# Key projection of tiles 6 to 13 fed with two float32r halves of x made by casting and accumulating transfers

### What does this kernel compute?

```python
def trunk_layer(x, p, gla_s0, ...):
    hn = rmsnorm(x, w_pre_mix)
    z = hn @ w_in
    q_g, k_g, v_g, og_g, lr_g, q_s, k_s, v_s = jnp.split(z, split_points(), axis=-1)
    log_a = jax.nn.log_sigmoid(lr_g @ gla_gate_up + gla_gate_b) / GLA_GATE_NORM
    o_g, s_new = gla_recurrence(q_g, k_g, v_g, log_a, gla_s0)   # S = S * exp(G_last) + k^T v
    ...                                                          # sliding-window heads
    h = x + rmsnorm(concat(o_g, o_s) @ w_out, w_post_mix)
    f = rmsnorm(h, w_pre_ffn)
    h = h + rmsnorm((silu(f @ w_gate) * (f @ w_up)) @ w_down, w_post_ffn)
    return h + sigmoid(h @ w_ple_gate) * (p @ w_ple_proj), ...
```

### Which lines change?

For tiles 6 to 13 p1a makes three float32r products for each of the 8 blocks of channels, high x high, low x high and high x low, in place of one float32 matmul (which the trace shows as two). The plain load of x is gone for these tiles. In its place GpSimd issues a casting transfer of x to float32r (p1cast), ScalarE writes the negated high half into the buffer of the low one (p1neg), and GpSimd then issues a second, accumulating transfer of the same x onto it (p1acc), which leaves x minus its high half. The weights' halves klh and kll are made once, kll in klw's place after tile 5's projection. The first loads of p2 come one pass later and wait for the last key projection.

```diff
--- before.py
+++ after.py
@@ -194,6 +194,7 @@
 LEAD = 2
 
 XT_RING, XK_RING = 3, 4
+HALVED, XH_RING = 6, 3
 XT_BLOCKS = HB
 
 SPLITS = [("W", k) for k in range(KM)] + [("X", k) for k in range(KM)] + [("O", k) for k in (4, 5, 6, 7, 0, 1, 2, 3)] \
@@ -339,11 +340,16 @@
         if j < 2:
             continue
         if j + 3 < PRE:
-            add("p1load", j + 3)
+            if j + 3 < HALVED:
+                add("p1load", j + 3)
             add("p1loadk", j + 3)
-        if j == PRE - 2:
+        if j == PRE - 1:
             for i in range(XK_RING):
                 add("p2load", i)
+        if HALVED <= j + 3 < PRE:
+            add("p1cast", j + 3)
+        if HALVED <= j + 2 < PRE:
+            add("p1acc", j + 2)
         if j == 2:
             opening()
         else:
@@ -358,6 +364,8 @@
                 add("p1d", j - 2)
             if 0 <= j - 1 < PRE:
                 add("p1l", j - 1)
+            if HALVED <= j + 2 < PRE:
+                add("p1neg", j + 2)
         beside(3 * j)
         for i in range(UNITS_AT[j]):
             if j == PRE:
@@ -383,6 +391,11 @@
             add(*item)
         if j % 2 and j + 2 < PRE:
             add("p1rs", (j + 1) // 2)
+        if j in (HALVED - 4, HALVED - 3):
+            add("klhi", j + 4 - HALVED)
+        if j == HALVED - 2:
+            for h in range(2):
+                add("kllo", h)
         for item in after[1:]:
             add(*item)
     for spot in sorted(window):
@@ -604,6 +617,7 @@
         zr = region("z_region", ZN * N * 4 + 2 * NX * 4 + 4 * N * 4)
         z = zr("z", [P, ZN, N])
         zsk, zsv, og = zr("zsk", [P, NX]), zr("zsv", [P, NX]), zr("og", [P, 4, N])
+        xt_hi_og = zr("xt_hi_og", [P, KM * P], f32r, at_=(ZN * N + 2 * NX) * 4)
         kl_raw = zr("kl_raw", [P, KM, KL], at_=0)
         xn = zr("xn", [P, KM, NX])
         pj = zr("pj", [P, KM, N], at_=0)
@@ -626,7 +640,9 @@
         R_SIZE = nc.sbuf_bytes_remaining // 1024 * 1024
         r = region("r_region", R_SIZE)
         klw = r("klw", [P, KM, KL])
+        kll = r("kll", [P, KM, KL], f32r, at_=0)
         xt_raw = [r(f"xt_raw{s}", [P, KM * P]) for s in range(XT_RING)]
+        xt_lo = [r(f"xt_lo{s}", [P, KM * P], f32r, at_=KM * KL * 4 + s * KM * P * 4) for s in range(XT_RING)]
         xk_raw = [r(f"xk_raw{s}", [P, D_MODEL]) for s in range(2)]
         lr_s = [r(f"lr_s{s}", [P, 3, LR_PAD]) for s in range(2)]
         lr_t = [r(f"lr_t{s}", [3 * LR_PAD, P], f32r) for s in range(2)]
@@ -636,6 +652,9 @@
         la_l = [r(f"la_l{s}", [P, GK], f32r) for s in range(2)]
         tok_stat = [r(f"tok_stat{i}", [P, PRE]) for i in range(5)]
         ss, rt, um, rs1, rs2 = tok_stat
+        klh = r("klh", [P, KM, KL], f32r)
+        xt_hi = [r(f"xt_hi{s}", [P, KM * P], f32r) for s in range(XH_RING - 1)]
+        xt_hi.append(xt_hi_og)
         p1_end = r.used()
 
         qm = r("qm", [P, 2, 2, P], at_=0)
@@ -655,7 +674,7 @@
         ub = [r(f"ub{t}", [P, 2, DV]) for t in range(NT)]
         egend = [r(f"egend{t}", [P, 2, 1]) for t in range(NT)]
         S = [r(f"S{t}", [P, 2, 4 * DV]) for t in range(NT)]
-        assert r.used() <= R_SIZE - XK_RING * HALF * 4 and p1_end <= R_SIZE - XK_RING * HALF * 4
+        assert r.used() <= R_SIZE - XK_RING * HALF * 4
         xk2 = [r(f"xk2_{s}", [P, HALF], at_=R_SIZE - (XK_RING - s) * HALF * 4) for s in range(XK_RING)]
         hsq = r("hsq", [P, 4, N], at_=0)
         hr, hu = r("hr", [P, 4, N]), r("hu", [P, 4, N])
@@ -679,6 +698,9 @@
         v_s2, v_gf2 = sem("v_s2"), sem("v_gf2")
         a_hi, v_lo = sem("a_hi"), sem("v_lo")
         a_klw, v_klw = sem("a_klw"), sem("v_klw")
+        a_klh, v_kll, a_neg = sem("a_klh"), sem("v_kll"), sem("a_neg")
+        xt_lo_in = [sem(f"xt_lo_in{s}") for s in range(XT_RING)]
+        xt_hi_in = [sem(f"xt_hi_in{s}") for s in range(XH_RING)]
         xt_in = [sem(f"xt_in{s}") for s in range(XT_RING)]
         xt_first = [sem(f"xt_first{h}") for h in range(2)]
         gates_in = sem("gates_in")
@@ -860,6 +882,8 @@
 
             def p2load(j):
                 s, h, t = j % XK_RING, j // PRE, PRE - 1 - j % PRE
+                if j < XK_RING:
+                    sp.wait_ge(t_kl, PRE)
                 wait(sp, t_p2, j - XK_RING + 1)
                 sp.dma_start(xk2[s][:], A["x_tok"][t, :, HALF * h:HALF * h + HALF]).then_inc(xk2_in[s], 16)
 
@@ -1022,8 +1046,22 @@
                     gp.wait_ge(p_ss, k - 1)
                 TT(ssq[:, 0:N], ssq[:, 0:N], sq[k % 2][:, 0:N], ALU.add).then_inc(p_ss, 1)
 
+            def p1cast(i):
+                s = i % XH_RING
+                gp.wait_ge(t_kl, i - XH_RING + 1)
+                gp.dma_start(xt_hi[s][:], A["x_ch"][PRE - 1 - i, :, :]).then_inc(xt_hi_in[s], 16)
+
+            def p1acc(i):
+                s = i % XT_RING
+                gp.wait_ge(a_neg, i - HALVED + 1)
+                gp.dma_start(xt_lo[s][:], A["x_ch"][PRE - 1 - i, :, :], accum_op=ALU.add).then_inc(xt_lo_in[s], 16)
+
             def step(what, *a):
-                if what == "tile":
+                if what == "p1cast":
+                    p1cast(*a)
+                elif what == "p1acc":
+                    p1acc(*a)
+                elif what == "tile":
                     t, s = a
                     if t == SMP:
                         decoding_tile(s)
@@ -1403,6 +1441,16 @@
                         act.wait_ge(kl_in[k // HB], 16)
                         A_(klw[:, k, :], kl_raw[:, k, :], ACT.Copy, scale=cols[:, W_RAW + k:W_RAW + k + 1]
                            ).then_inc(a_klw, 1)
+                elif what == "klhi":
+                    act.wait_ge(a_klw, KM // 2)
+                    act.wait_ge(v_klw, KM // 2)
+                    ks = slice(a[0] * HB, a[0] * HB + HB)
+                    A_(klh[:, ks, :], klw[:, ks, :], ACT.Copy).then_inc(a_klh, 1)
+                elif what == "p1neg":
+                    i, s = a[0], a[0] % XH_RING
+                    act.wait_ge(xt_hi_in[s], 16 * ((i - HALVED) // XH_RING + 1))
+                    act.wait_ge(t_kl, i - XT_RING + 1)
+                    A_(xt_lo[i % XT_RING][:], xt_hi[s][:].bitcast(f32), ACT.Copy, scale=-1.0).then_inc(a_neg, 1)
                 elif what in ("p1sq", "p1rs", "p1lr", "p1b", "p1l", "p1d"):
                     p1(what, *a)
                 elif what == "gprep":
@@ -1851,6 +1899,12 @@
                         dve.wait_ge(kl_in[k // HB], 16)
                         V.tensor_scalar(klw[:, k, :], kl_raw[:, k, :], cols[:, W_RAW + k:W_RAW + k + 1], None, ALU.mult
                                         ).then_inc(v_klw, 1)
+                elif what == "kllo":
+                    ks = slice(a[0] * HB, a[0] * HB + HB)
+                    dve.wait_ge(a_klh, a[0] + 1)
+                    dve.wait_ge(t_kl, HALVED)
+                    V.tensor_tensor(kll[:, ks, :], klw[:, ks, :], klh[:, ks, :].bitcast(f32), ALU.subtract
+                                    ).then_inc(v_kll, 1)
                 elif what in ("p1rs", "p1la", "p1b", "p1d"):
                     p1(what, *a)
                 elif what == "gprep":
@@ -2014,9 +2068,19 @@
                 s, b = i % 2, p1_bank(i)
                 if what == "p1a":
                     xt = xt_raw[i % XT_RING]
-                    if i:
+                    if 0 < i < HALVED:
                         pe.wait_ge(xt_in[i % XT_RING], 16 * (i // XT_RING + (i % XT_RING > 0)))
                     wait(pe, v_kt, i - 2)
+                    if i >= HALVED:
+                        pe.wait_ge(v_kll, 2)
+                        pe.wait_ge(xt_lo_in[i % XT_RING], 16 * ((i - HALVED) // XT_RING + 1))
+                        o, m = (xt_hi[i % XH_RING], xt_lo[i % XT_RING]), (klh, kll)
+                        for k in range(KM):
+                            for x_, (a_, b_) in enumerate(THREE):
+                                mm = MM(ps[:, b, 0:KL], o[a_][:, k * P:k * P + P], m[b_][:, k, :],
+                                        start=(k == 0 and x_ == 0), stop=(k == KM - 1 and x_ == 2))
+                        mm.then_inc(t_kl, 1)
+                        return
                     for k in range(KM):
                         if i == 0:
                             pe.wait_ge((a_klw, v_klw)[k % 2], k // 2 + 1)
```

### What does the profiler show before the change?

The page is one execution under the profiler, slowest core; times in us unless marked ns, Lnnn a source line. Parts: engine busy times, 40 slices in busy tenths (PEclk is TensorE's granted clock), DMA queues, the critical chain, the costliest instruction groups (busy, mean ns, idle before and its releaser), DMA issues.

```text
span 492.1 us, 8811 instructions; the slowest of 8 cores (487.8 to 492.1 us)
## 1 busy us (share of the span) xinstructions
PE 471.9 (96%) x3418; PEld 434.3 (88%) x3418; DVE 320.9 (65%) x640; ACT 254.4 (52%) x516; POOL 46.6 (9%) x81
## 2 busy tenths in 40 slices
PE   2899999999999999999999999999999999999897
PEld 2669988888987887889997999999999999999796
DVE  2367658846767128678958897777777744443693
ACT  3684576574754323226767565444544444444562
POOL 0006100000005354400100000000000000101000
PEclk9999999999999989999999999999999999999999
DMA  8989765453522533333663466566555555556441
GB/s 196 303 280 291 259 255 197 147 195 149 185 90 69 134 89 101 118 119 109 202 188 116 150 185 175 176 182 191 177 176 179 190 184 174 177 179 191 138 131 44
DMA packets 27641, 83.62 MB, mean 170 GB/s; under 512 B 3488, under 2 KB 5824, under 8 KB 27600
## 3 DMA queue, kind: packets, MB, share of 16 engines
q1 hardware_dynamic: 26960, 82.06, 53.0%
q0 software_dynamic: 640, 1.00, 0.8%
HBM read 81.69 MB, written 1.47 MB: 169 GB/s over the span
## 4 chain that ended last, share of the span: by engine, by line
PE 83%; DVE 6%; DMA 4%; ACT 3%; SPq 2%; issue 2%; DVEq 0%; ACTq 0%
PE ps L1961 53%; PE ps L2060 10%; PE ps L2024 8%; DMA w_raw<-in_w 4%; PE ps L1940 2%; PE ps L2083 1%; DVE wl L1460 1%; PE ps L1923 1%; PE ps L1991 1%; ACT wh L1073 1%; PE ps L2045 1%; PE ps L2154 1%; PE ps L2096 1%; PE ps L2170 1%; SPq L891 1%
## 5 line engine op out<-in xcount | busy, mean ns | idle before, releaser
L1460 DVE TENSOR_TENSOR wl<-w_raw,wh 128x1024 fp32r<-128x1024 f32 x100 | 123.3, 1234 | 72.4 <-ACT wh L1073 72.2
L1961 PE MATMUL ps<-xh,wh 128*128 128x264 f32 (+1 forms) x576 | 165.7, 288 | 1.2 <-DVE wl L1460 1.1
L1961 PE MATMUL ps<-xl,wh 128*128 128x264 f32 (+1 forms) x576 | 164.2, 285 | 0.0
L1961 PE MATMUL ps<-xh,wl 128*128 128x264 f32 (+1 forms) x576 | 164.1, 285 | 0.0
L1073 ACT ACTIVATE wh<-w_raw 128x1024 fp32r<-128x1024 f32 x100 | 105.5, 1057 | 87.8 <-PE ps L1961 77.5
L1961 PEld LDWEIGHTS ps<-xh,wh 128*128 128x128 f32 x576 | 108.5, 188 | 2.2 <-DVE wl L1460 2.0
L1961 PEld LDWEIGHTS ps<-xl,wh 128*128 128x128 f32 x576 | 108.5, 188 | 0.1
L1961 PEld LDWEIGHTS ps<-xh,wl 128*128 128x128 f32 x576 | 108.0, 188 | 0.0
L2024 PE MATMUL ps<-klw,xt_raw 128*128 128x272 f32 x224 | 55.6, 404 | 9.0 <-DMA xt_raw<-in_x_ch 9.0
L2024 PEld LDWEIGHTS ps<-klw,xt_raw 128*128 128x128 f32 x224 | 43.1, 197 | 18.0 <-issue 9.4
L2060 PE MATMUL ps<-kt,xk 128*128 128x256 f32 x224 | 52.8, 391 | 0.8 <-DVE ptl L1605 0.8
(11 more groups left out here) (263 smaller groups left out, 615.7 us busy)
## 6 DMA issues: line engine op xcount, KB each, us to landing
w_raw<-in_w SPq DMA_DIRECT2D x106, 512.0 KB, 4.5
xk_raw<-in_x_tok SPq DMA_DIRECT2D x14, 512.0 KB, 6.1
xk<-in_x_tok SPq DMA_DIRECT2D x28, 256.0 KB, 2.8
xt_raw<-in_x_ch SPq DMA_DIRECT2D x13, 512.0 KB, 5.3
kl_raw<-in_w_kl SPq DMA_DIRECT2D x2, 544.0 KB, 7.7
x<-in_x SPq DMA_DIRECT2D x2, 528.0 KB, 12.7
out_y<-x SPq DMA_DIRECT2D x8, 132.0 KB, 1.8
xt_raw<-in_x_ch SPq DMA_DIRECT2D x2, 256.0 KB, 8.0
```

Source lines behind the costliest of these rows:

```text
L1460: V.tensor_tensor(wl[s][:], w_raw[s], wh[(SPLIT_COUNT[n] - 1) % LARGE][:].bitcast(f32), ALU.subtract).then_inc(w_lo, 1)
L1961: mm = MM(out, w[a][:, at * P:at * P + P], o[b], start=(first and x_ == 0), stop=(last and x_ == 2), skip_group_check=True)
```

### What were the times without the change?

| | before |
|---|---|
| Median of 3 runs (each) | 510.93 us (513.96, 493.04, 510.93) |
| Profiled execution, its own time | 493.95 us |
| Span of the slowest core, all cores | 492.1 us, 487.8 to 492.1 |
| Busy: PE, DVE, ACT, POOL | 471.9, 320.9, 254.4, 46.6 us |
| Key projection L2024, 224 matmuls | first 9.0, last 137.0 us |
| 75 to 100 us: PE, DVE, ACT busy, DMA share | 24.69, 20.21, 15.93 us, 0.49 |
| 100 to 120 us: PE, DVE, ACT busy, DMA share | 20.00, 10.80, 11.42 us, 0.57 |
| 120 to 140 us: PE, DVE, ACT busy, DMA share | 20.00, 15.09, 14.10 us, 0.41 |

### What was predicted before the run?

The prediction took TensorE to set the time from 66 to 141 us, with the VectorE and ScalarE chain a little behind. It summed 494 - 4.6 + 4 + 2 = 495 us, range 487 to 515, within 2% at 0.64.

### What happened to the run time?

New time over old: 1.0134, so slower.

The kernel with the change takes 500.0 us where the one before takes 493.4 us, in the mean: a ratio of 1.0134, 95% interval 1.0098 to 1.017. It is slower, by less than 2%. (In some executions the cores of a die run at a lower clock; those are left out of the ratio, and lie in the medians: 500.25 us over four runs against 502.32 us.)

The account below looks back on a forecast made before the run.

Parts of the forecast that it names:

- The shorter projection: TensorE, tiles 6 to 13: 24 float32r products take 2.97 us where the float32 projection took 3.55, 0.58 us less a tile.
- Its sum over eight tiles: TensorE, hardly idle from 66 to 141 us: the shorter projections remove 4.6 us over eight tiles.
- The added ScalarE pass: Negation ahead of wh, 1.04 us a tile: TensorE waits and later wh and wl cost 3 to 5 us, entered as 4.
- The transfers: GpSimd's accumulating transfers: 7 to 9 us each against some 7.5 us of room; a few tiles wait, 2 us in all.
- The weights' halves: Four halvings of weights, about 1.2 us each, placed off TensorE; no term in the sum.

### Why the forecast of no change was wrong

The main cause of the measured 6.6 us (1.34% of 493 us): the negation of x, 1.04 us of ScalarE a tile, stands in the chain ScalarE, VectorE, TensorE that paces these passes, and takes the gain of the shorter projections and more (3.5 us in five of the passes, where it was cut to 8 of 1024 columns); the late second transfer of one tile adds the rest, 3.0 us. The ledger, each term from runs against the kernel before:

- The float32r products with only the casting transfers, without negation, accumulating transfers and the weights' low half: -2.8 us (ratio 0.9943).
- The added work and transfers, all but one tile's accumulating transfer: +6.5 us (0.9943 to 1.0074). Of this, 2.9 us went when the negation of five tiles was cut to 8 of 1024 columns and the weights' low half was not made (1.0074 to 1.0015), and the two passes in which only the low half was gone kept their length (7.75 and 11.40 us), so it had no part in it.
- The accumulating transfer of tile 11: +3.0 us (1.0074 to 1.0134).

Point by point:

- **The shorter projection was right for one tile.** Forecast: 0.58 us less of TensorE for each. Measured: 3.55 us to 3.0, and the passes that nothing else holds are 0.55 us shorter.
- **Its sum over eight tiles was too large.** Forecast: 4.6 us, because TensorE was never idle there. Measured with nothing else added: 2.8 us. A TensorE that is busy to the last tenth still had VectorE right behind it, and in the two passes that project tiles 6 and 13 the pace stayed the old one, with TensorE waiting for VectorE. With the added work in place the shorter projection was worth nothing beyond the noise: float32 products on the same halves gave 1.0079 against 1.0074.
- **The added ScalarE pass: right mechanism, too small.** This is the step that failed. Forecast: a TensorE that is faster waits for lr_t (the low-rank values that its gate matmul reads), and wh (the high half of a block of weights, which ScalarE makes and VectorE needs for the low half wl) comes 1 us later, 3 to 5 us of waits in all, entered as 4. Measured: 6.5 us, with the accumulating transfers of seven tiles in it. The forecast read the little slack on that chain (lr_t done at 89.64 for a step at 89.89), and then charged the later wh as if it mostly gave back what TensorE had gained. It also costs where nothing had been gained: the pass ahead of the first changed projection grew from 7.18 to 7.76 us, and in the next one, 0.84 us longer, wh, wl and the scores of the softmax were each 0.93 us later than before. And the forecast had no clock in it: the delay and the shorter projection together made TensorE wait 1.88 us for the scores on every core (0.31 before, 0.96 without the added work), and on three of the eight the granted clock fell behind the wait, which cost them 0.7 to 0.9 us more. Over the five passes from 89 to 129 us (times of the kernel before) the accumulating transfers as traffic are worth at most 0.5 us: with them and the negation cut to 8 columns the passes took 37.95 us, with neither 37.49, with both in full (but for one tile's transfer) 41.44. In the three passes ahead of these, 1.95 us longer with both than with neither, the two were not separated; the negation on GpSimd in place of ScalarE was slower (1.0231) for a reason of its own.
- **The transfers: right time, wrong room and price.** Forecast: 7 to 9 us from issue to landing, some 7.5 us of room, a few tiles waiting 1 or 2 us, 2 us in all. Measured: 6.4 to 8.8 us on one core, with the median 7.4, but the room, taken as if all passes were 7.29 us apart, differs from pass to pass: 4.2 us for tile 11, 7.8 us or more for the others. Where a pass holds a unit of the core's own projections (2.9 us of TensorE) the transfer is in time. Before tile 11 stand two passes without one, and there every core waited 2.0 to 4.3 us. On six cores the granted clock then fell to 0.5, which made the 24 products behind the wait 1.3 to 2.0 us longer. Without that transfer the kernel was 3.0 us faster.
- **The weights' halves** were taken to cost nothing on the path, and did: VectorE would have waited for wh in any case (1.78 us of waiting were left behind them).

So the forecast of 495 us against 494 (4.6 gained, 4 and 2 lost) becomes 2.8 gained, 6.5 and 3.0 lost. All three terms erred to the same side.

### What carries over to other kernels?

When TensorE looks full, ask which engine finishes just in time for it: an engine that hands over 0.25 us before it is needed is the limit as much as TensorE, and work added to its queue is paid again in the passes: here 1.04 us a tile cost between nothing and 1.5 us in a pass (5.83 us with and without it in one, 10.20 against 8.69 in another, the accumulating transfers counted in). A wait so made can cost once more if the clock falls behind it. Before feeding an engine by a two-step transfer (cast, negate, accumulate), take the shortest pass of the schedule, not the mean one, as the room for it. Price such a change by a kernel that has only the gain and one that has only the cost; here the first gave -2.8 us (0.9943), and the second, with float32 products and one accumulating transfer less, +3.9 us (1.0079).

### What the hardware did that was not expected

- **The clock fell after short waits.** After 3.64 us of idle TensorE on one core the granted clock went from 1.00 (2.4 GHz) to 0.50 (1.2 GHz), from 120.7 to about 124 us, and the distance between products of 272 columns from 0.125 to 0.227 us. The length of the wait alone does not settle it: the clock of a core that waited 2.04 us fell, and of two that waited 2.33 and 2.73 us it did not; earlier, after a wait of 1.88 to 1.90 us on every core, it fell on three of the eight. The Trainium skill, "TensorE: Matmul & The Clock Gate", Part 1, tells of a gate with two levels, and puts the distance between matmuls at the lower one at the columns over 1.2 GHz; for 272 columns that is 0.227 us, and the trace agrees.
- **A pass of GpSimd holds VectorE up.** Beside GpSimd's pass over 128x1024 a VectorE instruction on 128x2 with two SBUF inputs took 1.46 us in place of 0.16, and two subtractions 3.76 us in place of 2.49. The Trainium skill, "SBUF — State Buffer", section "SBUF: two separate sides", says that a VectorE instruction with two SBUF inputs contends with a GpSimd instruction that reads SBUF; the trace agrees in kind. The delays, 1.3 us each, are shorter than GpSimd's instruction, and GpSimd's own eight passes stayed at 2.76 to 2.82 us. The same negation took 2.80 us on GpSimd and 1.04 on ScalarE.
- **Casting and accumulating transfers took half as long again as plain ones, in the median.** From 58 us on, on core 7, the 512 KB of x landed 4.1 to 5.3 us after the issue by plain load (median 4.9, kernel before), 6.4 to 8.8 us by accumulating transfer (median 7.4) and 4.8 to 9.5 us by casting transfer (median 7.6). In the kernel with the casting transfers alone these took 4.8 to 6.4 us (median 5.8). GpSimd was held 0.54 us for each cast and 0.88 us for each accumulation.
